# Top-k selection of a product-key expert layer: who sums the one-hot products, VectorE or GpSimd

## The edit

The GpSimd multiplication of a head is followed, on GpSimd, by four additions by halves (8, 4, 2 and 1 ranks wide) for each of the two key halves; the last one writes the rows. VectorE's two reductions of a head disappear for heads 0 to 6 (`finish` becomes `weigh`). The last head keeps the old way (`pick_last`, `finish_last`). VectorE now waits for `picked` before it writes `is_rank` again.

```diff
+        def row(h, n):
+            return rows[:, :, n:n + 1, ds(h * TOPK, TOPK)].rearrange("p t o k -> p t (o k)")
+
         def pick_keys(pool, h):
 
+            for p, picked in enumerate((picked0, picked1)):
+                v = is_rank[p].rearrange("p (t k) a -> p t k a", t=NT)
+                keys_of = where[p][:, :, :].unsqueeze(2).broadcast_to([P, NT, TOPK, TOPK])
+                pool.wait_ge(ranked, 2 * h + p + 1)
+                pool.tensor_tensor(v, v, keys_of, ALU.mult).then_inc(weighted, 1)
+                pool.wait_ge(weighted, 2 * h + p + 1)
+                for n, half in enumerate((8, 4, 2)):
+                    pass_waits(pool, passed)
+                    pool.tensor_tensor(is_rank[p][:, :, 0:half], is_rank[p][:, :, 0:half], is_rank[p][:, :, half:2 * half], ALU.add).then_inc(folded, 1)
+                    pool.wait_ge(folded, 6 * h + 3 * p + n + 1)
+                pass_waits(pool, passed)
+                pool.tensor_tensor(row(h, p), v[:, :, :, 0], v[:, :, :, 1], ALU.add).then_inc(picked, 1)
+
+        def pick_last(pool):
+
+            h = H - 1
...
             pick_keys(pool, H - 2)
-            pick_keys(pool, H - 1)
+            pick_last(pool)
...
-            pe.wait_ge(step, H * steps)
+            pe.wait_ge(step, H * steps + 2)
...
                 for p in range(2):
+                    if not first:
+                        dve.wait_ge((picked0, picked1)[p], h)
+                        pass_waits(dve, passed)
                     dve.tensor_tensor(is_rank[p], over_heads(ranks, TK), over_columns(rank[:, p, :], TOPK), ALU.is_equal).then_inc(ranked, 1)
 
-            def finish(h, own):
...
+            def weigh(h, own):
 
                 dve.wait_ge(raised, h + 1)
                 own.did(dve.tensor_reduce(total[:, :], shifted[:, :, :], X, ALU.add))
                 own.wait()
                 own.did(dve.reciprocal(inv[:, :], total[:, :]))
-                dve.wait_ge(picked0, h + 1)
-                own.did(dve.tensor_reduce(row(0), keys_of(0), X, ALU.add))
                 own.wait()
-                dve.tensor_tensor(row(2), shifted[:, :, :], over_columns(inv[:, :], TOPK), ALU.mult)
-                dve.wait_ge(picked1, h + 1)
-                own.did(dve.tensor_reduce(row(1), keys_of(1), X, ALU.add))
+                own.did(dve.tensor_tensor(row(h, 2), shifted[:, :, :], over_columns(inv[:, :], TOPK), ALU.mult))
+
+            def finish_last(own):
+
+                h = H - 1
+                weigh(h, own)
+                for p, picked in enumerate((picked0, picked1)):
+                    dve.wait_ge(picked, h + 1)
+                    own.did(dve.tensor_reduce(row(h, p), is_rank[p].rearrange("p (t k) a -> p t k a", t=NT), X, ALU.add))
```

More of the change, by code:

```diff
@@ L2656, in top_experts @@
             sem(n) for n in ("step", "passed", "ranked", "picked0", "picked1", "shifted_done", "raised", "rows_turned", "rows_kept"))
-        steps = 2 * 4 + 11 + 4
+        weighted, folded = sem("weighted"), sem("folded")
+        steps = 2 * 4 + 11 + 3
         block = ctx.enter_context(nc.Block())
@@ L2876, in search, with select @@
                 own.did(dve.tensor_copy(where[s][:, :, :], at[s][:, :, :]))
-            def select(h, own, between=None):
+            def select(h, own, between=None, first=False):
                 for a0, a1, nb, at0 in ((0, TOP_A, TOPK, 0), (TOP_A, TOPK, TOP_B, WIDE)):
@@ L2956, in head @@
             def head(h, first=False):
-                own = Steps(dve, step, h * steps - 4)
+                own = Steps(dve, step, h * steps - 3)
                 if first:
@@ L2964, in head @@
                 if not first:
-                    finish(h - 1, own)
-                select(h, own)
-                assert own.n == steps - (4 if first else 0), own.n
+                    weigh(h - 1, own)
+                select(h, own, first=first)
+                assert own.n == steps - (3 if first else 0), own.n
             head(0, first=True)
@@ L2981, in _ @@
             next_tile(2)
-            finish(h - 1, own)
+            weigh(h - 1, own)
             select(h, own, between=lambda: next_tile(3))
             next_tile(4)
-            own = Steps(dve, step, H * steps - 4)
-            finish(H - 1, own)
+            own = Steps(dve, step, H * steps - 3)
+            finish_last(own)
 GATE_BLOCK = 48
```

## The computation

```python
def peer(x, w_q, sub_keys, u_tab, v_tab):            # 8 heads, 2 x 128 sub-keys, top 16
    ...
        q = (xb @ w_q).reshape(blk, PEER_HEADS, 2, PEER_D_HALF)
        s = jnp.einsum('nhpd,phkd->nhpk', q, sub_keys).astype(jnp.float32)
        sv, si = lax.top_k(s, PEER_TOPK)
        cand = (sv[:, :, 0, :, None] + sv[:, :, 1, None, :]).reshape(blk, PEER_HEADS, PEER_TOPK * PEER_TOPK)
        cidx = (si[:, :, 0, :, None] * PEER_N_KEYS + si[:, :, 1, None, :]).reshape(blk, PEER_HEADS, PEER_TOPK * PEER_TOPK)
        tv, ti = lax.top_k(cand, PEER_TOPK)
        eidx = jnp.take_along_axis(cidx, ti, axis=-1)
        gates = jax.nn.softmax(tv, axis=-1)
    ...
```

## Where the time went without the edit

| what | value |
|---|---|
| time, median of 3 runs | 5774.83 us (5773.47 to 5775.92) |
| the profiled execution's own time | 5777.46 us |
| its span | 5775.6 us |
| TensorE busy | 5572.8 us (96%) |
| VectorE busy | 3329.8 us (58%) |
| GpSimd busy | 781.2 us (14%) |
| mean granted TensorE clock | 0.980 |

### Its profile

The page is one execution under the profiler, slowest core; times in us unless marked ns, Lnnn a source line. Parts: engine busy times, 40 slices in busy tenths (PEclk is TensorE's granted clock), DMA queues, the critical chain, the costliest instruction groups (busy, mean ns, idle before and its releaser), DMA issues. The chain is left out here.

```text
span 5775.6 us, 95752 instructions
## 1 busy us (share of the span) xinstructions
PE 5572.8 (96%) x35846; PEld 5449.3 (94%) x35846; DVE 3329.8 (58%) x7754; ACT 1315.5 (23%) x2393; POOL 781.2 (14%) x494
## 2 busy tenths in 40 slices
PE   8999999998998998998899998999999999999999
PEld 6999998986888997998899998999999999999998
DVE  3236402123766354899887885666666666666665
ACT  3113211122333013222333332111211112111122
POOL 0332323322221233323000000000000000000000
PEclk9999999999998998999999999999999999999999
DMA  4222224343112445222366566433444333443332
GB/s 159 62 62 92 96 88 111 112 157 105 48 45 60 141 126 128 57 59 52 108 165 152 146 172 171 96 89 89 92 99 97 89 89 90 98 99 89 89 89 82
DMA packets 1220495, 584.44 MB, mean 101 GB/s; under 512 B 915240, under 2 KB 1158952, under 8 KB 1217381
## 3 DMA queue, kind: packets, MB, share of 16 engines
q1 hardware_dynamic: 928800, 453.31, 30.0%
q10 hardware_dynamic: 290400, 124.94, 8.0%
q0 software_dynamic: 1152, 4.19, 0.3%
HBM read 410.77 MB, written 171.59 MB: 101 GB/s over the span
## 5 line engine op out<-in xcount | busy, mean ns | idle before, releaser
L3384 DVE TENSOR_TENSOR yT<-yT,ex_y 128x352 f32<-128x352 f32 x1512 | 787.6, 521 | 779.4 <-PE ex_y L3244 779.4
L2572 PE MATMUL ea_banks<-h_high,ea_uT_high 128*128 128x352 f32 x3072 | 1009.2, 329 | 39.1 <-DVE ea_uT_low L2605 23.8
L2572 PE MATMUL ea_banks<-h_high,ea_uT_low 128*128 128x352 f32 x3072 | 992.9, 323 | 0.0
L2572 PE MATMUL ea_banks<-h_low,ea_uT_high 128*128 128x352 f32 x3072 | 991.6, 323 | 0.0
L3244 PE MATMUL ex_y<-ex_c_high,w_mb_high 128*128 128x352 f32 x3024 | 976.0, 323 | 4.2 <-DVE yT L3384 4.2
L3244 PE MATMUL ex_y<-ex_c_low,w_mb_high 128*128 128x352 f32 x3024 | 973.1, 322 | 0.0
L3244 PE MATMUL ex_y<-ex_c_high,w_mb_low 128*128 128x352 f32 x3024 | 971.8, 321 | 0.0
L2572 PEld LDWEIGHTS ea_banks<-h_high,ea_uT_high 128*128 128x128 f32 x3072 | 581.8, 189 | 40.9 <-issue 26.2
L2572 PEld LDWEIGHTS ea_banks<-h_low,ea_uT_high 128*128 128x128 f32 x3072 | 583.1, 190 | 0.0
L2572 PEld LDWEIGHTS ea_banks<-h_high,ea_uT_low 128*128 128x128 f32 x3072 | 581.5, 189 | 0.0
L3244 PEld LDWEIGHTS ex_y<-ex_c_high,w_mb_high 128*128 128x128 f32 x3024 | 568.4, 188 | 4.5 <-DVE yT L3384 4.5
(11 more groups left out here) (495 smaller groups left out, 9401.0 us busy)
## 6 DMA issues: line engine op xcount, KB each, us to landing
ex_gate<-tmp_gates SPq DMA_DIRECT2D x128, 528.0 KB, 6.4
w_mb_raw<-in_peer_v SPq DMA_DIRECT2D x128, 512.0 KB, 5.7
w_in_raw<-in_w_in SPq DMA_DIRECT2D x88, 512.0 KB, 3.8
ea_u_raw<-in_peer_u SPq DMA_DIRECT2D x268, 128.0 KB, 4.1
tmp_acts<-ea_coef ACTq DMA_DIRECT2D x64, 528.0 KB, 2.7
tmp_gates<-yT SPq DMA_DIRECT2D x11, 3072.0 KB, 9.4
tmp_gates<-sg_out SPq DMA_DIRECT2D x11, 3072.0 KB, 9.5
ex_kept<-tmp_acts SPq DMA_DIRECT2D x64, 528.0 KB, 7.2
```

The costliest lines, as they stand in the source:

```text
L2572: last = pe.matmul(acts.banks[:, n, 0:CH], a[:, c, :], b[:, c, chunk(n)], start=(c == 0 and a is acts.uT_high[s] and b is high), stop=(c = ...
L3384: dve.tensor_tensor(at, at, ps_y[:, n, 0:CH], ALU.add).then_inc(summed, 1)
```

## Timing with the edit

Change in run time: -0.28%.

The changed kernel takes 5760.15 us (median of 9 runs, 5751.94 to 5765.14); the kernel before took 5775.55 us in the same comparison (9 runs, 5773.47 to 5777.65). The ratio is 0.9972, 95% interval 0.9964 to 0.9981: 15.4 us less. The time lies inside the forecast range, 0.85 us from its slow end of 5761 us (two of the nine runs lie outside it); the gain is about half of the 28 us behind the forecast of 5747 us.

The account below looks back on a forecast made before the run. VectorE bounds the later heads at 53.86 us, then TensorE at 49.83: 24.2 us over six periods plus 5.1 us in the last head make 29.3 us, less 1 to 2 us for weights and casts, giving 5747 us, range 5737 to 5761.

Parts of the forecast that it names:

- the 28 us behind the forecast of 5747 us: Whole kernel: the expected gain, a sum of 29.3 us with 1 to 2 us taken off.
- 29.3 us in all: Selection heads: 4.03 us for each of six periods between heads 1 and 7, 24.2 us, plus 5.1 us in the last.
- the weights within about 1 us of being late: Next query weights, split by GpSimd behind its additions: ready within about 1 us of when TensorE wants them.
- nothing to be given back behind the heads: Stages behind the heads: they only start earlier and are bound by TensorE, so no gain is lost there.
- GpSimd's additions at 5.8 us for each half: GpSimd in each head: 2160 elements of additions a half at 2.7 ns each, 5.8 us, 11.7 us a head.
- I take 1 to 2 us off for this and for small casts of VectorE that GpSimd's work may lengthen: Selection heads: 1 to 2 us deducted from the gain for query weights split behind GpSimd's additions and for lengthened VectorE casts.
- VectorE at 48.8 us a head: VectorE in the heads: 53.86 us less 5.1 us of reductions, under TensorE's 49.83 us, which then sets the period.
- Late weights: Rival in the experiments, no chance given: GpSimd's additions hold back query weights, TensorE waits 2.2 us a head, VectorE only follows.

## Review

### Why the prediction was half right

**The main cause.** The change gained 15.4 us (5760.15 against 5775.55) and not the 28 of the forecast because two small casts of VectorE are held up until GpSimd's running instruction ends. VectorE gave up 5.1 us of reductions a head; its two casts of 144 key numbers grew from 1.03 and 0.23 us to 2.64 and 1.57 us, 2.95 us a head back. With those casts (and the waits that guard them) moved to a place where GpSimd is idle, and nothing else changed, they took 0.23 us each and the kernel 5750.4 us, 26.7 us under the kernel before measured beside it.

**What held.** The forecast said that VectorE sets the pace of a head (53.86 us) and TensorE would take over at 49.83 us once the reductions were gone, which gives 4.03 us for each of six heads and the full 5.1 us in the last, 29.3 us in all. With the reductions gone and no additions on GpSimd, the stretch of the heads (from ScalarE's scores of the second head to its first copy of the finished rows) became 28.7 us shorter, and the kernel 27.4. The forecast had the weights within about 1 us of being late: with the casts moved, TensorE waited for them twice from 2420 to 2630 us, 0.7 us together, and putting a block of weights first shortened the stretch by 1.4 us. It expected nothing to be given back behind the heads: in the profiled runs their stretch is 15.85 us shorter and the span 18.0; the difference of 2.1 is mostly that the changed run's heads began 1.64 us earlier.

**What came out by luck.** The measured time lies in the forecast range of 5737 to 5761 us, but 0.85 us from its end, and the range was not worked out from the casts that used it up. The forecast also had GpSimd's additions at 5.8 us for each half, from 2.7 ns an element of its products. They measured 2.64, 1.41, 0.67 and 0.44 us, 5.2 us, or 5.9 us with the gaps of 0.18 to 0.29 us ahead of each. Two misses cancel there: the 6.2 us a product was the mean of 7.4 and 5.1 us, and the longer one holds 2.4 us of waiting for VectorE, so a product without the wait runs at 2.2 ns an element; and the forecast had no term for the gaps.

**The step that failed.** "I take 1 to 2 us off for this and for small casts of VectorE that GpSimd's work may lengthen", where "this" is weights that come late. The mechanism was named and its size was wrong: the casts alone cost some 12 us. The same two instructions, moved, gave the stretch of the heads 11.8 us back, and another 1.4 came with a block of weights split first. The forecast had VectorE at 48.8 us a head, under TensorE's 49.83; it needed 52.03 us and went on setting the pace. Head by head, from one first product of GpSimd to the next, the changed kernel takes 2.1 to 2.3 us more than the one with no additions in five of the seven intervals, and 0.9 and 1.0 us more in the other two, 12.8 us in all. Of the 28.7 us that taking the reductions away is worth, 15.85 were left.

With the timelines of the kernel before, the size could have been estimated ahead. A cast costs what is left of the GpSimd instruction that it meets. In the kernel before it met a cast of GpSimd of 1.06 us and took 1.03. In both kernels VectorE's first cast starts 16.0 us behind the start of GpSimd's first product. Additions of 5.9 us between the two products put the second product, 5.15 us long, at 13.4 to 18.5 us behind that start, where the cast stands; and 11.8 us of additions put the last split of the weights, 2.4 us long, at 29.1 to 31.5, where the second cast stands (at 30.0). It was not the additions themselves that the casts met, but the instructions behind them.

**Which mechanism.** The traces show who waits for whose end: each of the twelve casts of the changed kernel that took over 0.24 us ends 0.08 to 0.10 us after GpSimd's instruction, while the searches, the transposes of tables and the splits of tables out of PSUM keep their times beside the same work of GpSimd (nine MAX8 in 1.80 to 1.84 us and a transpose in 1.26 us, with and without it). The Trainium skill says why, in "SBUF — State Buffer", "SBUF: two separate sides": the port pair that VectorE and GpSimd share "is an exclusive lock, not a bandwidth split", and of GpSimd's instruction and a VectorE instruction that needs the pair (one in a 2-port mode, or with two SBUF inputs against a GpSimd instruction that reads SBUF) whichever starts first keeps it for the whole instruction. The trace agrees in both directions. A product of GpSimd that starts at 2532.41, while VectorE's second one-hot comparison of two SBUF inputs runs until 2534.80, takes 7.43 us and the other of the same size 5.15 us: the 2.3 us between them are the 2.4 us that the comparison had left. The Trainium skill, on the same page under "Who interferes with whom", counts a copy or cast within SBUF among the instructions that can take the shared pair, and a reduction on trn2 not. The trace agrees here too: the one reduction of the kernel before that ran beside a product of GpSimd took 2.55 us like the others. So the change took away instructions of VectorE that don't wait for GpSimd and kept those that do. That the casts run in such a 2-port mode here was not tried by itself; what the runs show is that they wait.

**Late weights.** The other reading was that GpSimd's additions delay the query weights and that TensorE sets the pace by waiting for them; the trace of the changed kernel has 7.6 us of such waits. It is refuted as the main cause: with VectorE's casts moved and GpSimd's program unchanged, the waits from 2420 to 2630 us fell from 7.4 to 0.7 us. In the same window the kernel before had TensorE wait 8.8 us for VectorE's tables and not for weights, and the changed one had it wait for weights and not for tables: the waits seem to have taken the place of those for the tables, as VectorE, which never waited for scores there, would have kept its pace anyway. Splitting a block first with the casts left where they were was not run. The weights' own cost, once the casts are out of the way, is about 1.4 us by one trace each.

### What to carry to other kernels

When work goes from VectorE to GpSimd, count more than the durations on both engines: lay the new timeline of GpSimd beside VectorE's and look at each cast or copy within SBUF that now falls into a long GpSimd instruction. A cast of 0.23 us costs what is left of that instruction, here up to 2.7 us. Look in the trace of before for instructions of one form with two durations (0.23 and 1.03 us here): they show that VectorE already waits for GpSimd there. Here such small instructions were put where GpSimd waits for VectorE anyway, just ahead of the one-hot rows, and that regained 11.8 us.

### What the runs showed of the hardware that was not expected

The waiting is for the end of one GpSimd instruction, not for the end of its stretch of work. The casts of 2.6 us met the product of 5.15 us, those of 1.6 us the split of 2.4 us, and those of 1.0 us in the kernel before a cast of 1.05 us. By that, one long instruction should be a worse neighbour than several short ones of the same work; no run split one to try it.

GpSimd waits for VectorE as well. In every head its first product takes 7.3 to 7.4 us and its second 5.0 to 5.2, as the first starts while a one-hot comparison of VectorE still has 2.4 us to run. So a duration of GpSimd read from a trace can hold a wait.

The changed kernel's 9 runs lie within 13.2 us and the kernel before's 9 beside them within 4.2. That doesn't show that the change makes the time scatter: 14 later runs of the kernel before lie within 13.2 us too.
